# A loop over three head pairs of an attention phase, written out on every engine

## The diff under test

The loop over the pairs becomes a Python loop on each of the four engines. The body is emitted three times, with g a constant, so all wait targets and addresses in it are constants. Nothing else differs: the order of work on each engine, the tiles and the semaphores stay.

```diff
@@ attention_phase, sync @@
-            with sp.Fori(0, PAIRS - 1) as g:
+            for g in range(PAIRS - 1):
                 for j, off in enumerate((0, K_OFF, V_OFF)):
...
@@ tensor @@
             turn_dv(0, 0)
             turn_dv(0, 1)
-            with pe.Fori(0, PAIRS - 1) as g:
+            for g in range(PAIRS - 1):
                 attend(g)
                 projections(g + 1)
             attend(PAIRS - 1)
@@ scalar @@
-            with act.Fori(0, PAIRS - 1) as g:
+            for g in range(PAIRS - 1):
                 attend(g, True)
                 projections(act, g + 1, split_piece, take)
             attend(PAIRS - 1, False)
@@ vector @@
-            with dve.Fori(0, PAIRS - 1) as g:
+            for g in range(PAIRS - 1):
                 attend(g, True)
                 projections(dve, g + 1, split_piece, take)
             attend(PAIRS - 1, False)
```

## The computation

```python
def stick_breaking_attention(q, k, v):
    ...
    for blk in range(seq // Q_BLOCK):
        ...
        z = jnp.einsum('bhtd,bhsd->bhts', q[:, :, q0:kv], k[:, :, :kv]).astype(jnp.float32) * inv_sqrt_d
        past = s_pos < t_pos
        log_stay = jnp.where(past, jax.nn.log_sigmoid(-z), 0.0)
        log_between = lax.cumsum(log_stay, axis=3, reverse=True) - log_stay
        a = jnp.where(past, jnp.exp(jax.nn.log_sigmoid(z) + log_between), 0.0)
        outs.append(jnp.einsum('bhts,bhsd->bhtd', a.astype(v.dtype), v[:, :, :kv]))
```

## Where the time went without the edit

| | |
|---|---|
| time, median of 3 runs | 2663.47 us (2660.86 to 2664.42) |
| the profiled execution's own time | 2662.99 us |
| its span | 2661.3 us, 38150 instructions |
| TensorE busy | 2410.4 us (91%) |
| VectorE busy | 1585.2 us (60%) |
| ScalarE busy | 1233.2 us (46%) |
| instruction DMA, queues q8 and q14 | 0.84 MB and 0.40 MB |

### Profiler output for the unedited kernel

The page is one execution under the profiler, slowest core; times in us unless marked ns, Lnnn a source line. Parts: engine busy times, 40 slices in busy tenths (PEclk is TensorE's granted clock), DMA queues, the critical chain, the costliest instruction groups (busy, mean ns, idle before and its releaser), DMA issues. The chain is left out here.

```text
span 2661.3 us, 38150 instructions
## 1 busy us (share of the span) xinstructions
PE 2410.4 (91%) x11818; PEld 1857.1 (70%) x11819; DVE 1585.2 (60%) x1610; ACT 1233.2 (46%) x1764; POOL 621.7 (23%) x595
## 2 busy tenths in 40 slices
PE   5999999999999599999999899659999999999970
PEld 2886575575675487878777688548888888888850
DVE  2467846738658445454443544458567875658838
ACT  3334746737657423232322322127556765547733
POOL 0110000000000243535252111014334543434520
PEclk9999999999999799999999999769999999999995
DMA  7323032151220455555543544148778996679976
GB/s 250 116 100 131 17 106 94 35 147 39 63 77 5 144 161 173 169 177 161 186 150 118 168 158 157 57 183 334 267 270 319 384 349 226 207 286 383 394 233 281
DMA packets 227051, 484.00 MB, mean 182 GB/s; under 512 B 23365, under 2 KB 138565, under 8 KB 201350
## 3 DMA queue, kind: packets, MB, share of 16 engines
q1 hardware_dynamic: 188870, 360.16, 37.5%
q0 software_dynamic: 30736, 105.42, 13.9%
q10 hardware_dynamic: 7344, 17.18, 1.7%
HBM read 399.85 MB, written 82.85 MB: 181 GB/s over the span
## 5 line engine op out<-in xcount | busy, mean ns | idle before, releaser
L1741 DVE TENSOR_TENSOR moe_low<-all_expert_raw,moe_high 128x2048 fp32r<-128x2048 f32 x192 | 431.1, 2287 | 62.5 <-ACT moe_high L1881 62.5
L1881 ACT CAST moe_high<-all_expert_raw 128x2048 fp32r<-128x2048 f32 x192 | 357.1, 1909 | 38.0 <-issue 25.5
L915 DVE TENSOR_TENSOR_SCAN att_prod<-att_stay,att_prod,all_causal 128x512 f32<-128x512 f32 x192 | 233.1, 1267 | 36.0 <-ACT att_stay L800 35.4
L1030 PE MATMUL mix_gate_ps<-mix_hT_high,mix_wg_high 128*128 128x512 f32 x512 | 201.1, 393 | 36.1 <-DVE mix_hT_low L1140 24.8
L1032 PE MATMUL mix_gate_ps<-mix_hT_high,mix_wg_low 128*128 128x512 f32 x512 | 200.0, 391 | 0.0
L1031 PE MATMUL mix_gate_ps<-mix_hT_low,mix_wg_high 128*128 128x512 f32 x512 | 200.0, 391 | 0.0
L809 ACT COPY att_prodT<-att_turned 128x512 f32<-128x512 f32 (+3 forms) x320 | 153.2, 531 | 98.8 <-PE att_turned L706 98.5
L1169 DVE TENSOR_TENSOR mix_gate<-mix_gate,mix_branch_ps 128x512 f32<-128x512 f32 x64 | 43.9, 686 | 237.3 <-PE mix_branch_ps L1032 237.3
L1006 POOL MEMSET mod<- 128x3072 f32 x1 | 2.7, 2658 | 677.3 <-POOLq L77 677.3
L706 PE MATMUL att_turned<-all_ident,att_prod 128*128 128x128 f32 x1088 | 157.5, 283 | 2.0 <-DVE att_prod L915 1.8
L800 ACT ACTIVATE att_stay<-att_z 128x512 f32<-128x512 f32 (+3 forms) x320 | 157.4, 558 | 1.1 <-PE att_z L694 1.1
(11 more groups left out here) (299 smaller groups left out, 5752.4 us busy)
## 6 DMA issues: line engine op xcount, KB each, us to landing
all_expert_raw<-in_w_exp_gate SPq DMA_DIRECT2D x64, 1024.0 KB, 7.8
all_expert_raw<-in_w_exp_up SPq DMA_DIRECT2D x64, 1024.0 KB, 8.5
all_expert_raw<-in_w_exp_down SPq DMA_DIRECT2D x64, 1024.0 KB, 9.5
mix_raw_g<-in_w_in SPq DMA_DIRECT2D x64, 512.0 KB, 4.0
att_x<-hT_rows SPq DMA_DIRECT2D x100, 256.0 KB, 3.2
mix_raw_mod<-in_w_ada POOLq DMA_DIRECT2D x32, 512.0 KB, 5.2
sum_rows<-att_zero SPq DMA_DIRECT2D x18, 512.0 KB, 5.9
fr_early<-in_w_ada SPq DMA_DIRECT2D x8, 1024.0 KB, 7.4
```

What stands on the lines that cost most here:

```text
L915: dve.tensor_tensor_scan(prod[:, n % PROD_RING, h, 0:m * P], stay[:, n % 2, h, 0:m * P], mask, start, ALU.mult, ALU.max).then_inc(prod_don ...
L1030: pe.matmul(to, w[0][:, k], x[0][:, k], start=(k == 0), stop=False)
L1741: eng.tensor_tensor(low[:, c], raw[:, c], high[:, c].bitcast(F32), ALU.subtract).then_inc(low_done[c], 1)
L1881: act.copy(high[:, c], raw[:, c]).then_inc(high_done[c], 1)
```

## Expected

The prediction took TensorE to bound the attention passes and the projections between them. Turns 6.5 + 7.5, clock 2.5 and constant waits 0.5 summed to 17 us saved; likeliest time 2646.5 us, range 2640 to 2656 us.

## Measured

Change in run time: -0.64%.

The kernel with the loop written out takes 2646.81 us (median of 4 runs, 2644.71 to 2648.64) against 2663.94 us before (4 runs). The ratio is 0.9936, with a 95% interval from 0.9923 to 0.995: faster by 0.64%, about 17 us (13.3 to 20.5 us by the interval). The profiled execution took 2644.71 us, its span is 2643.1 us with 36909 instructions.

What follows compares the result with a forecast made beforehand.

Steps and rivals of the forecast that it cites:

- The turn as the term: At the two pass boundaries crossing the loop's branch, TensorE's branches cost 6.5 and 7.5 us more than the third boundary.
- The clock: After the second boundary, 4 us at granted clock 0.50 lose 2 to 3 us; shorter gaps should keep full clock.
- Constants in the waits: In the steps inside a pass, constant wait targets give at most 1 us, entered as 0.5 us.
- The rival: Longer instruction streams fetched while weights and zeros move: waits stay, some three more of 2.74 us, about 2672 us; slower 0.06.

## Review

### Why the prediction was right, and which of its terms were off

**The main cause.** The kernel is 17 us faster because the turns of the loop are gone. At each of the two turns (the branch from the end of the loop's body back to its head) TensorE, ScalarE and VectorE all stood still for some microseconds, with packets of instructions arriving in the stalls, at a place where TensorE has nothing to hide it. In the traces two passes with their projections took 178.70 and 182.84 us before and 173.12 and 173.10 us after, 15.3 of the 17 us. The instruction queues (q8, which follows TensorE's loop, and q14, which follows ScalarE's and VectorE's) carried 101 packets before and 79 after. With the loop left on one engine only, the other three written out, most of the 15.3 us came back: 14.3 us with TensorE's, 15.0 with ScalarE's, 12.5 with VectorE's. That the gain hangs on the turns is shown by these runs. That a turn is a fetch of instructions is read from the packets, and from a run that kept all loops and only held the DMA burst of 4.5 MB a trip away from the turns: the stalls got shorter (ScalarE's first 1.03 us against 3.75).

The Trainium skill says the same of the mechanism (Runtime: NRT & Kernel Launch, Instruction fetch mechanics): the sequencer fetches ahead only in sequence, and a taken branch to a block it no longer holds waits for a fetch. The trace agrees, with 7 packets more for each of the three engines when it loops, and stalls of 2.9 to 5.0 us on ScalarE and VectorE.

**The turn as the term.** The prediction took the turn from the trace by comparing two boundaries between passes that cross the branch with one that leaves the loop. From the end of the projections to the matmul after ScalarE's copy of dv, the differences of v, it read 10.16 and 11.14 us against 3.63, so 6.5 and 7.5 us. The place and the sign were right. The size was off by 1 us each: it counted from the end of TensorE's last work before an idle time, and at the quiet boundary the first scores had already run by then, at the looping ones not. Counted from the start of the last projection matmul the distances are 10.99 and 11.97 us before and 5.37 us after, so 5.6 and 6.6 us. Together they are 12.2 us where 14.0 stood in the sum: 1.8 us too much. Not all of it is waiting. TensorE's idle times add up to 5.55 and 6.55 us before (2.06 + 2.74 + 0.75, and 1.69 + 4.11 + 0.75) and to 1.82 us after (0.75 + 1.07), so 3.7 and 4.7 us; the other 1.9 us of each is TensorE being busy longer.

**The clock.** It was put at 2.5 us, for a stretch of 4 us at 0.50 after the second turn. The stretch was longer: 0.50 from 598 us on, and still 0.53 in the mean from 606 to 610 us. From the matmul after the copy of dv to the first scores that wait for a sigmoid, 6 us later at full clock, the second pass lost 3.15 us (9.15 against 6.00 us), and the first nothing (5.99 us), as there the clock was back at 1.00 by 422 us. After the change it stays at 1.00 through both boundaries. The kind of loss is right, and as counted here it was 0.6 us too small. The clock also sits inside the turns themselves: eight turnings of the differences of v took 1.97 us at 0.50 and take 1.09 us now. If most of the 1.9 us a turn of longer busy time is the clock's, its whole share is nearer to 6 than to 3 of the 15.3 us (an estimate from these rows).

**Constants in the waits.** Given up to 1 us, and 0.5 in the sum. It is nothing that can be seen: from the third pass to the fourth, whose steps and projections still ran inside the loop with waits computed from a register, the kernel before took 173.09 us, and the written out passes take 173.10 to 173.12.

**The sum.** 17 us was forecast and 17.1 measured, but this closeness is partly luck. By the traces the two turns are worth 15.3 us; the errors above (1.8 and 0.5 too much, 0.6 too little) cancel against the 1.8 us that the medians show beyond the two passes. No run explains these, and they need not be an effect: the interval of the gain, 13.3 to 20.5 us, holds 15.3 too.

**What the argument left out.** It was made from TensorE's rows alone, as if the branch were TensorE's. By it, writing out the loop on TensorE alone would bring most of the gain; that was run, and it brought nothing that the time shows (ratio 0.9998, 0.9989 to 1.0008), since TensorE then waited 4.68 and 4.81 us for VectorE. The forecast held because the change took the loop from all engines.

**The rival.** The way to end slower that the prediction named was a longer instruction stream that comes late while weights and zeros are moving. It didn't happen: at the first boundary, with the DMA engines full (share 1.08 from 412 to 416 us), the written out stream shows no wait for issue, and both loaded boundaries take the same 5.37 us as the quiet third one. Nor is the stream four times as long: the body stands three times where it stood once, and less was fetched in total. The burst did matter for the looping kernel: held back by seven steps, with all loops kept, the two passes took 355.3 us instead of 361.5.

### What to carry to other kernels

The hardware loop cost at its turn, not in its body: some 5.6 to 9.7 us a turn, clock included, and nothing for waits computed from registers. If the turn falls where the engines depend on each other closely, look at every engine's idle time before its first instruction of the body, not at the bottleneck's alone: the stalls lie side by side, and taking away all but one won 0.3 to 2.8 of 15.3 us. If the loop has to stay, keep large transfers away from the turn; here that gave back 6.2 of 15.3 us in the traces, and 0.3 to 5.9 us by the times.

### What the runs showed of the hardware

- Beside a burst of some 300 GB/s ScalarE's stall at the branch was 2.9 to 3.75 us and VectorE's 3.3 to 5.0 us; with the burst held back they were 0.9 to 1.0 and 2.4 to 2.5 us. TensorE's came in two parts: 1.7 to 2.3 us ahead of the first matmul of the body and 2.5 to 4.3 us after three matmuls beside the burst, 1.4 to 2.0 and 2.2 to 2.5 us without. Each part had one packet of 16 KB on q8 beside it. The second part stayed at that matmul when 16 empty instructions were put ahead of the loop; why it is there is open.
- Instruction packets are 16 KB on the queue that follows TensorE's loop (44 packets, 0.72 MB) and 8 KB on the one that follows ScalarE's and VectorE's (35 packets, 0.29 MB). A loop run three times took seven packets more than the same code written out three times, on each of the three engines.
- ScalarE loaded its table at the head of the loop on every trip, 1.28 us each, three in all; written out, one load ahead of the first pass serves all four, so the loads at the pass boundaries weren't needed. The Trainium skill has the same figure for the instruction, about 1283 ns (ScalarE: Activation LUTs, What ACT_TABLE_LOAD costs).
- The granted clock fell to 0.50, the lower level, while TensorE stood at a turn (idle for 2.06 and 2.74 us at the first, 1.69 and 4.11 us at the second). After the first turn it was back at 1.00 from 422 us on; after the second it was 0.50 until past 606 us and 0.53 in the mean from there to 610 us, though the matmuls had started again at 598 us and TensorE was busy for the whole of the last 4 us. With idle times of 0.75 and 1.07 us at the boundaries it stayed at 1.00.
